# Making the memory tokens' keys and values in the prologue of the prompt HGRN stage

## The edit

`stage_memory` leaves the list of stages, and a class `Memory` with the same steps, split by engine, is called inside `stage_hgrn`. Its tiles lie beside HGRN's; its PSUM is HGRN's own (`p_a` for the transposes, `p_d` for the values, `p_on` for the keys), so TensorE waits for both copies before its first chunk. The copies out of PSUM are ScalarE's now, not VectorE's, and the norms wait for the tokens alone, not for the weights.

```diff
+class Memory:
...
+    def norms(self, act):
+        act.wait_ge(self.x_loaded, 16)
...
+    def copies(self, act):
+        act.wait_ge(self.mm, 1)
+        s.activation(self.z[:], self.p_z[:], ACT.Copy).then_inc(self.out, 1)
+        act.wait_ge(self.mm, 2)
+        s.activation(self.kT[:], self.p_k[:].rearrange("p (c m) -> p c m", c=2), ACT.Copy).then_inc(self.out, 1)
+    def normalise(self, dve):
+        dve.wait_ge(self.rstd, self.MT + 2)
...
+    def take(self, dve):
+        dve.wait_ge(self.loaded, 32)
...
+    def product(self, pe):
+        pe.wait_ge(self.loaded, 32)
+        pe.wait_ge(self.hT_done, self.MT)
...
@@ stage_hgrn
+        flat = p_a[:].rearrange("p c h n -> p c (h n)")
+        memory = Memory(nc, r, I, O, S, K, [flat[:, t, :] for t in range(2)], p_d, p_on)
@@ sync
             load(0)
+            memory.load(sp)
             load(1)
+            memory.store(sp)
             for k in range(NBLK):
                 load(k + 2)
...
             sp.wait_ge(o_stored, 16 * NBLK)
+            memory.stored_all(sp)
@@ scalar
             s.activation(lb["ln_lb"][:], lb["floored"][:], ACT.Ln, scale=float(2 ** 60)).then_inc(bounds_act, 1)
+            memory.norms(act)
             gate_forget(0)
             gate_decay(0)
             decays(0)
             decays(1)
+            memory.copies(act)
             for j in range(NCH):
@@ vector
             gate_logs(0)
+            memory.normalise(dve)
+            memory.take(dve)
             gate_scan(0)
@@ tensor
+            memory.turn(pe)
+            memory.product(pe)
+            pe.wait_ge(memory.out, 2)
             for j in range(NCH):
...
-def stage_memory(nc, I, O, S, K):
...
-          stage_sample_fox, stage_sample_nsa, stage_sample_hgrn, stage_memory, stage_mix,
+          stage_sample_fox, stage_sample_nsa, stage_sample_hgrn, stage_mix,
```

More of the change, by code:

```diff
@@ L1719, in hgrn_gates, with __init__, load, store @@
     return low, gain, vector, scalar
+class Memory:
+    MT = MEM // P
+    def __init__(self, nc, r, I, O, S, K, p_turn, p_z, p_k):
+        self.nc, self.I, self.O, self.S, self.K = nc, I, O, S, K
+        self.w, self.gain = r.sb("mem_w", [P, KC, 512]), r.sb("mem_gain", [P, KC])
+        self.x, self.squares, self.ss = r.sb("mem_x", [P, self.MT, D]), r.sb("mem_squares", [P, D]), r.sb("mem_ss", [P, self.MT])
+        self.hT = r.sb("mem_hT", [P, KC, MEM])
+        self.z, self.kT = r.sb("mem_z", [P, self.MT, 512]), r.sb("mem_kT", [P, 2, MEM])
+        self.p_turn, self.p_z, self.p_k = p_turn, p_z, p_k
+        self.x_loaded, self.loaded, self.rstd, self.xn, self.turned, self.hT_done, self.mm, self.out, self.stored = (
+            r.sem("mem_" + n) for n in ("x_loaded", "loaded", "rstd", "xn", "turned", "hT_done", "mm", "out", "stored"))
+    def load(self, sp):
+        sp.dma_start(self.x[:], self.I["mem_prompt"].rearrange("(t p) d -> p t d", p=P)).then_inc(self.x_loaded, 16)
+        sp.dma_start(self.gain[:], self.I["g_mem"].rearrange("(c p) -> p c", p=P),
+                     allow_slow_non_contiguous=True).then_inc(self.loaded, 16)
+        sp.dma_start(self.w[:], self.I["xa_wkv"].rearrange("(c p) n -> p c n", p=P)).then_inc(self.loaded, 16)
+    def store(self, sp):
+        sp.wait_ge(self.out, 2)
+        sp.dma_start(self.O["xa_kv_p"].rearrange("(t p) n -> p t n", p=P), self.z[:]).then_inc(self.stored, 16)
+        sp.dma_start(self.S["xa_k"].rearrange("(c p) m -> p c m", p=P), self.kT[:]).then_inc(self.stored, 16)
+    def stored_all(self, sp):
+        sp.wait_ge(self.stored, 32)
+    def norms(self, act):
+        s = self.nc.scalar
+        step = Steps(act, self.rstd)
+        act.wait_ge(self.x_loaded, 16)
+        for t in range(self.MT):
+            step(s.activation(self.squares[:], self.x[:, t, :], ACT.Square, accum_out=self.ss[:, t:t + 1]))
+        step(s.activation(self.ss[:], self.ss[:], ACT.Ln, scale=1.0 / D, bias=self.K["eps"][:]))
+        step(s.activation(self.ss[:], self.ss[:], ACT.Exp, scale=-0.5))
+    def copies(self, act):
+        s = self.nc.scalar
+        act.wait_ge(self.mm, 1)
[4 more added lines that the diff above has]
+        dve.wait_ge(self.rstd, self.MT + 2)
+        for t in range(self.MT):
+            self.nc.vector.tensor_scalar(self.x[:, t, :], self.x[:, t, :], self.ss[:, t:t + 1], None, ALU.mult).then_inc(self.xn, 1)
+    def take(self, dve):
+        dve.wait_ge(self.loaded, 32)
+        for t in range(self.MT):
+            dve.wait_ge(self.turned, t + 1)
+            self.nc.vector.tensor_tensor(self.hT[:, :, t * P:(t + 1) * P], self.p_turn[t].rearrange("p (c q) -> p c q", c=KC),
+                                         bc(self.gain[:], 2, P), ALU.mult).then_inc(self.hT_done, 1)
+    def turn(self, pe):
+        for t in range(self.MT):
+            pe.wait_ge(self.xn, t + 1)
+            for c in range(KC):
+                last = self.nc.tensor.transpose(self.p_turn[t][:, c * P:(c + 1) * P], self.x[:, t, c * P:(c + 1) * P],
+                                                self.K["ident"][:])
+            last.then_inc(self.turned, 1)
+    def product(self, pe):
+        mm = self.nc.tensor.matmul
+        pe.wait_ge(self.loaded, 32)
+        pe.wait_ge(self.hT_done, self.MT)
+        for t in range(self.MT):
+            for c in range(KC):
+                last = mm(self.p_z[:, t, :], self.hT[:, c, t * P:(t + 1) * P], self.w[:, c, :], start=(c == 0), stop=(c == KC - 1))
+        last.then_inc(self.mm, 1)
+        for n in range(2):
+            for c in range(KC):
+                last = mm(self.p_k[:, n * MEM:(n + 1) * MEM], self.w[:, c, n * P:(n + 1) * P], self.hT[:, c, :],
+                          start=(c == 0), stop=(c == KC - 1))
+        last.then_inc(self.mm, 1)
```

## The program it belongs to

```python
def _mem_kv(mem, W, l):                      # mem: (1, 256, 1024)
    m = _rms(mem, W['g_mem'][l])
    return (m @ W['xa_wkv'][l]).reshape(...)  # xa_wkv: (1024, 512)

def _prompt_layer(x, mem, W, l, lb):
    fq, fk, fv, ff, hq, hf, hi, hg, nq, nkv, ng, ux, ug = _project(x, W, l)
    ...
    o_b, S = _hgrn2(hq, hf, hi, hg, lb, ...)
    ...
    x = _mix_residual(x, o_a, o_b, o_c, o_d, W, l)
    xa_kv = _mem_kv(mem, W, l)
    x = _cross_and_ffn(x, xa_kv, W, l)
```

## The kernel as it stood

| | before |
|---|---|
| time, median of 3 runs | 4522.3 us (4517.56 to 4523.45) |
| the profiled execution: its span | 4510.9 us |
| TensorE busy in the span | 3762.7 us, 83% |
| VectorE, ScalarE busy | 1959.3 us (43%), 1491.7 us (33%) |
| HGRN stage, first to last instructions | about 1424 to 1716 us of the span |
| memory stage, table load to the next stage's | 2233.0 to 2283.0 us of the span |

### Profiler output for the unedited kernel

One profiled execution on the slowest core, in us unless ns is written; L12 is line 12 of the kernel. 1 busy time (PEld: TensorE's weight loads), 2 busy tenths in 40 slices (PEclk: granted clock), 3 DMA queues, 4 the chain that ended last, 5 costly groups with the idle time before them and its releaser, 6 DMA issues. The chain is left out here.

```text
span 4510.9 us, 50016 instructions
## 1 busy us (share of the span) xinstructions
PE 3762.7 (83%) x18532; PEld 2697.6 (60%) x18532; DVE 1959.3 (43%) x2982; ACT 1491.7 (33%) x2438; POOL 588.2 (13%) x908
## 2 busy tenths in 40 slices
PE   8999965899995664577559986769999999999997
PEld 6778843655562552342324444458788788788875
DVE  4122135877764776332213325533453443443333
ACT  3122123344444544121102214332432343343232
POOL 2001001354555000212010100000000000000000
PEclk9999965999998677687579987789999999999998
DMA  4233222111111001635153302643343233333222
GB/s 148 88 98 121 77 58 67 49 45 31 43 29 66 6 29 59 212 121 180 40 170 103 100 28 69 216 158 94 108 135 103 100 118 118 108 112 103 75 75 77
DMA packets 260783, 421.46 MB, mean 93 GB/s; under 512 B 48291, under 2 KB 150034, under 8 KB 259090
## 3 DMA queue, kind: packets, MB, share of 16 engines
q1 hardware_dynamic: 216054, 293.06, 20.3%
q0 software_dynamic: 35248, 119.86, 8.1%
q10 hardware_dynamic: 9248, 5.46, 0.4%
HBM read 335.89 MB, written 84.50 MB: 93 GB/s over the span
## 5 line engine op out<-in xcount | busy, mean ns | idle before, releaser
L2970 PE MATMUL ff_p<-ff_h,ff_wl 128*128 128x512 f32 x1024 | 403.1, 394 | 30.6 <-DVE ff_wl L3178 23.5
L3178 DVE TENSOR_TENSOR ff_wl<-ff_w_raw,ff_w 128x2048 fp32r<-128x2048 f32 x128 | 293.4, 2292 | 309.9 <-ACT ff_w L3066 309.0
L3031 PE MATMUL ff_p<-ff_w,ff_yl 128*128 128x512 f32 x1024 | 404.1, 395 | 11.3 <-DVE ff_yl L3188 9.6
L3031 PE MATMUL ff_p<-ff_wl,ff_yh 128*128 128x512 f32 x1024 | 401.2, 392 | 0.0
L2970 PE MATMUL ff_p<-ff_hl,ff_w 128*128 128x512 f32 x1024 | 400.8, 391 | 0.0
L3031 PE MATMUL ff_p<-ff_w,ff_yh 128*128 128x512 f32 x1024 | 400.7, 391 | 0.0
L2970 PE MATMUL ff_p<-ff_h,ff_w 128*128 128x512 f32 x1024 | 400.7, 391 | 0.0
L1490 ACT ACTIVATE att_e<-att_p 128x512 f32<-128x512 f32 (+3 forms) x432 | 205.1, 509 | 311.5 <-PE att_p L1378 308.2
L3066 ACT ACTIVATE ff_w<-ff_w_raw 128x2048 fp32r<-128x2048 f32 x128 | 244.6, 1911 | 150.5 <-PE ff_p L3031 113.0
L1542 DVE TENSOR_REDUCE att_mx<-att_p 128x1 f32<-128x512 f32 (+3 forms) x432 | 230.0, 571 | 85.4 <-PE att_p L1409 60.7
L3188 DVE TENSOR_TENSOR ff_yl<-ff_y,ff_yh 128x512 fp32r<-128x512 f32 x256 | 171.4, 689 | 199.6 <-ACT ff_yh L3080 199.6
(11 more groups left out here) (726 smaller groups left out, 7068.0 us busy)
## 6 DMA issues: line engine op xcount, KB each, us to landing
ff_w_raw<-in_w_ff SPq DMA_DIRECT2D x128, 1024.0 KB, 5.3
att_raw<-scratch_feat SPq DMA_DIRECT2D x72, 256.0 KB, 4.2
scratch_feat<-proj_f SPq DMA_DIRECT2D x68, 256.0 KB, 2.0
smp_fox_kv<-in_cache_fox_kv SPq DMA_DIRECT2D x64, 256.0 KB, 5.4
smp_fox_kv<-in_cache_fox_kv POOLq DMA_DIRECT2D x64, 256.0 KB, 5.7
proj_w_raw<-in_w_in POOLq DMA_DIRECT2D x24, 512.0 KB, 4.1
proj_w_raw<-in_w_in POOLq DMA_DIRECT2D x40, 256.0 KB, 4.0
proj_x<-in_x_prompt POOLq DMA_DIRECT2D x16, 512.0 KB, 4.3
```

The lines of the kernel that those rows point to most:

```text
L2970: last = mm(p[:, bank, :], lhs(a, c), b[:, c, :], start=(c == 0 and a is wl), stop=(c == KC - 1 and a is w and b is h))
L3031: last = mm(bank, a[:, v % NY, cols], b[:, U % 2, o:o + 512], start=(q == 0 and s == 0 and a is yl), stop=(q == UB - 1 and s == 3 and a is ...
L3178: v_.tensor_tensor(wl[:, U % 2, :], w_raw[:, U % 2, :], w[:, U % 2, :].bitcast(F32), ALU.subtract).then_inc(w_lo, 1)
```

## On the chip

The edit saved 1.0% of the run time.

The kernel takes 4473.1 us after the change (median of 4 runs, 4467.2 to 4481.5), against 4519.9 us before (4 runs, among them the three given above). The ratio is 0.9899, with a 95% interval of 0.9883 to 0.9915: some 47 us (38 to 53) less. 4477 us had been forecast.

The account below looks back on a forecast made before the run. The prediction took the time to be set by stages running one after another, each costing its whole length. Removing the memory stage (-50.0) and delaying HGRN (+5.0) gave -45, from 4522.3 to 4477 us, range 4467 to 4488.

Parts of the forecast that it names:

- The main cause: Memory stage in the row of stages: its whole 50.0 us, table load to next stage's, goes; TensorE multiplies for only 23.2.
- ScalarE's norms are hidden by VectorE's gate logarithms: HGRN prologue: ScalarE's two squares and short Ln and Exp fall during VectorE's gate logarithms, so they should be hidden.
- VectorE's and TensorE's part just fits in the 5.9 us in which VectorE waits for ScalarE: HGRN prologue: first normalise to first product takes 5.8 us, fitting VectorE's 5.9 us gap if the weights have landed.
- TensorE's first transpose of the chunk loop comes about 5.3 us later, a warm clock gives back one or two, 5 us are lost: HGRN prologue's end: first transpose moves from 1472.1 to about 1477.4; warm TensorE may return one or two us in first chunk.
- The sum: -50 + 5 = -45 us: Whole kernel: -50.0 for the departed memory stage, +5.0 for HGRN's delay, taking 4522.3 to 4477 us.
- The loads might stand in the way of HGRN's own: HGRN prologue's queue: 3 MB memory input puts work in series, returning all 50 us, near 4526; held unlikely, slower 0.02.

## Review

### Why the prediction was right, and where its sum was off

The main cause is as forecast. The memory tokens' stage stood alone in a row of stages and cost 50.0 us from its table load to the next one's; 50.3 us are gone from that place. Its work found idle engines in the HGRN prologue. That it is the overlap which counts was shown by putting the same work in series in the same stage: 37 of the 50 us came back in the trace, and the kernel took 4506.4 us beside 4464.7. What remains, about 13 us, is what a stage of its own cost here beside that: by the traces some 8 us of waiting for its loads, which in the HGRN stage falls into the 7.9 us that HGRN waits for its own; 4 us between the last copy and the next stage's table load; and 1 us of work.

- *ScalarE's norms are hidden by VectorE's gate logarithms.* Right: they ran from 1441.7, and ScalarE's next pass waited for VectorE, not the other way round.
- *VectorE's and TensorE's part just fits in the 5.9 us in which VectorE waits for ScalarE.* Right, to within 0.2 us: the wait shrank from 6.0 to 0.18 us, and from the first normalise to the first product it took 5.9 us where 5.8 had been reckoned. The weights had landed in time.
- *TensorE's first transpose of the chunk loop comes about 5.3 us later, a warm clock gives back one or two, 5 us are lost.* This term, 5 us in the sum, was mis-sized. The transpose came 3.0 us later after the stage's start (4.3 in a second profile of the same kernel), since the products took 20.9 us (22.4 in the second) instead of 23.2: fewer of them ran at the lower clock (granted 1.00 from the first product on in the one profile, 0.51 over the first 3 us in the other). And the first chunk took 15.2 us instead of 18.5, since it now starts at full clock. Net, chunk 1, the second, started 0.5 us earlier in one profile and 0.8 us later in the other, not 5 us later. With 25 products that nobody reads put ahead of the loop in the kernel before, and nothing else, the first chunk also took 15.2 us, which puts the 3.3 us down to the clock.
- *The sum: -50 + 5 = -45 us.* The trace makes it -50.3 for the stage that left and -0.5 to +0.8 for the HGRN stage up to chunk 1; the measured medians say -47, with an interval of 38 to 53, and in a second set the medians lie 54 apart (by the ratio 43, with an interval of 30 to 56). Five us are within what the medians can't separate; the term was judged by the trace. That 4477 lies 4 us from the measured 4473.1 doesn't bear the term out, then. Nor does it that the whole HGRN stage was 4.1 and 4.6 us longer in the two profiles of the kernel after than in the one of before: without the memory work it was 3.5 us longer too.
- *The loads might stand in the way of HGRN's own.* They didn't: ScalarE's first gate pass started 7.9 us after the stage's table load, 8.3 before.

With the memory work left out of the changed kernel, the time was 4473.1 us, no less than with it (4473.1 and 4464.7 us in two sets), and chunk 1 started at 66.7 us against 66.5 and 67.8. So in the HGRN stage the work costs no more than about 1 us. The LRU stage behind it took 83.4 and 83.2 us in the two profiles after, against 80.2 before and 80.5 without the memory work; so 3 us there may be its price, which the medians can't tell.

The profiled execution fell by only 31 us. Most of the other 16 are not the change's: the sampled FoX stage, which it doesn't touch, took 223 us in that execution and 208 in the next one of the same code (210 before), with a granted clock of 0.71 against 0.76. The HGRN loop behind chunk 1 was also some 4 us longer than in the one profile of before (248.7 against 244.1), but it was 247.9 with the memory work left out and 248.2 in the kernel before with those 25 products; so it isn't the memory work. From chunk 1 to chunk 8 all profiles take 119.5 to 120.3 us, so what was won or lost by chunk 1 stays; from chunk 8 to chunk 15 the one of before took 100.9 us and every other 103.0 to 106.0, and why stays open. The 3 us of the LRU stage lie mostly in its gate products, which ran longer at a lower granted clock in both profiles after (the last 12 records 6.15 us at 0.84, 4.46 us at 0.95 to 0.99 in all others); why the clock was lower there stays open too.

### What to carry to other kernels

A short stage that depends on nothing near it costs its whole latency when stages run in a row (here 50.0 us for 23 us of TensorE's work); look for a stage with engines idle in its prologue, and fit the chain's pieces into the waits that already exist there, engine by engine. When a chain delays TensorE's start, read the chunk after it too: work ahead of it may pay its delay back through the clock (here 2.8 and 4.1 us of delay, 3.3 us back). Compare the distance of fixed marks from their stage's start, not spans, when the effect is below the scatter of whole executions.

### What the runs showed of the hardware

TensorE's granted clock decides more here than expected. The same first chunk took 18.5 us when TensorE came from idling (granted 0.50) and 15.2 us when it came from products (1.00), and it did so in every profile: 18.48 before, with the memory work in series and with it left out, 15.2 in both profiles after and in both of the kernel before with products that nobody reads. Where in a row of products the clock turns full differs between executions of one kernel: the products for the values took 13.97 us in one profile after and 15.46 in the other. The Trainium skill, "TensorE: Matmul & The Clock Gate", Part 1, says that the count of slow matmuls at the start varies from run to run of the same kernel, which these two numbers agree with.

One fp32 product of 128x512 is recorded as two matmuls. 50 of them, which nobody reads, took 45.7 us ahead of the first chunk, 0.9 us each, with a granted clock of 0.74 in the first 10 us and 1.00 in the other 35.
